# Raw slots, load order and a split carry in a hybrid decoder trunk

**Trace summary.** One profiled execution on the slowest core, in us unless ns is written; L12 is line 12 of the kernel. 1 busy time (PEld: TensorE's weight loads), 2 busy tenths in 40 slices (PEclk: granted clock), 3 DMA queues, 4 the chain that ended last, 5 costly groups with the idle time before them and its releaser, 6 DMA issues.

```text
span 287.8 us, 3858 instructions; the slowest of 8 cores (285.8 to 287.8 us)
## 1 busy us (share of the span) xinstructions
PE 272.6 (95%) x1424; PEld 226.0 (79%) x1424; DVE 182.7 (63%) x243; ACT 173.3 (60%) x242; POOL 43.9 (15%) x56
## 2 busy tenths in 40 slices
PE   6799999989999999999999999997999999999981
PEld 2588888669999999999979765775888888888850
DVE  4568315256831343337766945999997798868882
ACT  3476768563122463426747875768869687758762
POOL 6000000110023223222112220008101101011000
PEclk9999999999999999999999999999999999999997
DMA  7999797427402200020427899869999999999911
GB/s 151 296 329 328 273 293 259 148 73 219 149 0 73 75 0 2 0 73 9 137 78 208 286 296 303 297 216 282 335 266 322 347 346 343 323 298 332 332 57 73
DMA packets 17074, 59.18 MB, mean 206 GB/s; under 512 B 2320, under 2 KB 2448, under 8 KB 17056
## 3 DMA queue, kind: packets, MB, share of 16 engines
q1 hardware_dynamic: 17056, 58.94, 64.5%
HBM read 58.41 MB, written 0.52 MB: 205 GB/s over the span
## 4 chain that ended last, share of the span: by engine, by line
PE 77%; DMA 12%; DVE 4%; ACT 3%; POOL 1%; issue 1%; SPq 0%; ACTq 0%; DVEq 0%
PE psum L1092 18%; PE psum L993 14%; PE psum L1231 11%; DMA raw<-w_all 10%; PE psum L1254 7%; PE psum L1121 5%; PE psum L1159 4%; PE psum L1087 3%; PE psum L1135 3%; PE psum L1146 3%; PE psum L1177 2%; DMA x_raw<-xt 2%; PE psum L1015 2%; DVE rc_lo L717 2%; PE psum L1041 1%; POOL m_buf L516 1%
## 5 line engine op out<-in xcount | busy, mean ns | idle before, releaser
L717 DVE TENSOR_TENSOR rc_lo<-raw,rc_hi 128x1024 fp32r<-128x1024 f32 x49 | 58.9, 1240 | 11.6 <-ACT rc_hi L528 11.3
L717 DVE TENSOR_TENSOR rb_lo<-raw,rb_hi 128x1024 fp32r<-128x1024 f32 x39 | 46.9, 1221 | 21.0 <-ACT rb_hi L528 20.4
L528 ACT ACTIVATE rc_hi<-raw 128x1024 fp32r<-128x1024 f32 x49 | 50.1, 1058 | 8.8 <-DMA raw<-w_all 8.8
L1092 PE MATMUL psum<-xt_hl,rb_hi 128*128 128x352 f32 (+2 forms) x224 | 52.0, 318 | 1.3 <-DVE rb_lo L717 1.0
L528 ACT ACTIVATE rb_hi<-raw 128x1024 fp32r<-128x1024 f32 x39 | 40.5, 1056 | 14.6 <-PE psum L1092 10.7
L1092 PEld LDWEIGHTS psum<-xt_hl,rb_hi 128*128 128x128 f32 x224 | 37.9, 188 | 1.9 <-DVE rb_lo L717 1.4
L1092 PE MATMUL psum<-xt_hl,rb_lo 128*128 128x352 f32 (+2 forms) x112 | 35.3, 315 | 0.0
L993 PE MATMUL psum<-wv_hi,xt_hl 128*128 128x512 f32 x112 | 35.1, 393 | 0.1
L516 POOL TENSOR_TENSOR m_buf<-m_buf 128x512 f32<-128x512 f32 x8 | 13.2, 1648 | 85.0 <-ACT m_buf L687 85.0
L993 PEld LDWEIGHTS psum<-wv_hi,xt_hl 128*128 128x128 f32 x112 | 21.1, 188 | 5.2 <-issue 0.5
L993 PE MATMUL psum<-wv_lo,xt_hl 128*128 128x512 f32 x56 | 22.0, 392 | 0.0
(11 more groups left out here) (192 smaller groups left out, 537.8 us busy)
## 6 DMA issues: line engine op xcount, KB each, us to landing
raw<-w_all SPq DMA_DIRECT2D x91, 512.0 KB, 9.1
row<-x_rows SPq DMA_DIRECT2D x9, 512.0 KB, 6.4
x_raw<-xt SPq DMA_DIRECT2D x7, 520.0 KB, 11.8
x_tok<-x_rows SPq DMA_DIRECT2D x1, 512.0 KB, 4.7
g_final_b<-g_final SPq DMA_DIRECT2D x1, 512.0 KB, 9.6
out<-o_buf SPq DMA_DIRECT2D x2, 256.0 KB, 2.6
head<-head SPq DMA_DIRECT2D x1, 396.0 KB, 3.1
x_raw<-xt SPq DMA_DIRECT2D x1, 256.0 KB, 6.5
```

The source lines that it names most:

```text
L528: nc.scalar.activation(parts(n)[0], raw[raw_slot(n)][:], ACT.Copy).then_inc(hi_done, 1)
L717: nc.vector.tensor_tensor(lo, raw[raw_slot(n)][:], hi.bitcast(F32), ALU.subtract).then_inc(lo_done, 1)
L1092: ins = nc.tensor.matmul(dst, w, x, start=(k == 0 and i == 0), stop=(k == KT - 1 and i == len(passes) - 1))
```

**Timings so far.**

- times, three runs: 290.48, 298.4, 314.28 us; median 298.4
- profiled execution: time 289.5 us, span 287.8 us
- spans of the 8 cores: 285.8 to 287.8 us
- TensorE busy: 272.6 us (95%)
- VectorE, ScalarE, GpSimd busy: 182.7, 173.3, 43.9 us
- chain by engine: PE 77%, DMA 12%, DVE 4%, ACT 3%, POOL 1%
- HBM read: 58.41 MB, 205 GB/s over the span

**Reference program.**

```python
u = rms_norm(h, g_mix) @ w_in
c_b, c_c, c_x, p_in, q, k, v = jnp.split(u, SPLITS, axis=-1)
y_conv = c_b * causal_dwconv(c_c * c_x, w_conv)
y_pool = multiscale_pool(p_in, w_pool, pool_scale)
# stick-breaking attention, 8 heads of 64:
log_keep = jnp.where(mask, jax.nn.log_sigmoid(-z), 0.0)
between = lax.cumsum(log_keep, axis=3, reverse=True) - log_keep
a = jnp.where(mask, jnp.exp(jax.nn.log_sigmoid(z) + between), 0.0)
...
h = h + jnp.concatenate([y_conv, y_pool, y_attn], axis=-1) @ w_out
m = rms_norm(h, g_mlp) @ w_up
h = h + jnp.square(jax.nn.relu(m)) @ w_down
return rms_norm(h, g_final)[:, N_META:]
```

**Patch.** Raw slots 11 to 14 are new: three behind the old four, one in the last 4 KB of the attention scratch. From the first pool chunk on, chunks go round eight slots instead of four, and in the deep phase round fifteen instead of eleven. At the start the second x block waits for the head transfer, the small vector table is loaded last, and the gains for x come with the head. The low part of the first pool chunk is made ahead of the row copies. In attention group 0 VectorE splits the carry in `l_hi` and `l_lo` and the carry matmul becomes two fp32r ones; in group 1 it stays one fp32 matmul. `later` holds one group only, so it is zeroed again between the groups. GpSimd's clearing of the query tiles waits for the first value low part.

```diff
-HEAD_W = HEAD_G + 8
+HEAD_W = HEAD_G + D // P
...
-    later = at("later", [P, 2, 2, 2, PW], F32, o + 20480)
+    later = at("later", [P, 2, 2, PW], F32, o + 20480)
+    l_hi = at("l_hi", [P, 2, PW], F32R, o + 24576)
+    l_lo = at("l_lo", [P, 2, PW], F32R, o + 26624)
...
+    EXTRA = region(3 * CW * 4)
+    raw += [at(f"raw{i}", [P, CW], F32, EXTRA + (i - 11) * 4096) for i in range(11, 14)]
+    raw += [at("raw14", [P, CW], F32, AR + 28672)]
...
-    RAW_DEEP = (4, 5, 6, 0, 7, 8, 9, 10, 1, 2, 3)
+    RAW_RING = (11, 12, 13, 14, 0, 1, 2, 3)
+    RAW_DEEP = (4, 5, 6, 11, 12, 13, 14, 0, 1, 2, 7, 8, 9, 10, 3)
 
     def raw_slot(n):
-        return n % 4 if n < RAW_AT else RAW_DEEP[(n - RAW_AT) % len(RAW_DEEP)]
+        if n < POOL_AT:
+            return n % 4
+        return RAW_RING[(n - POOL_AT) % len(RAW_RING)] if n < RAW_AT else RAW_DEEP[(n - RAW_AT) % len(RAW_DEEP)]
...
-        return head[:, HEAD_G:HEAD_G + 1] if k == 0 else vec[:, G_MIX + k:G_MIX + k + 1]
+        return head[:, HEAD_G + k:HEAD_G + k + 1]
...
-                elif raw_slot(n) >= 4:
+                elif raw_slot(n) == 14:
+                    sp_eng.wait_ge(v_ready, NB + 1)
+                elif 4 <= raw_slot(n) < 11:
                     sp_eng.wait_ge(z_ready, NT if raw_slot(n) < 7 else SLOTS)
...
+            sp_eng.wait_ge(head_loaded, 16)
             load_x(FIRST)
-            sp_eng.dma_start(vec[:], vecs).then_inc(vec_loaded, 16)
             for j in range(1, V_CHUNKS):
                 load_chunk(j)
                 load_x(FIRST + 2 * j - 1)
                 load_x(FIRST + 2 * j)
+            sp_eng.dma_start(vec[:], vecs).then_inc(vec_loaded, 16)
...
+            pool.wait_ge(wv_lo_done, 1)
             for q in (q_hi, q_lo):
                 nc.gpsimd.memset(q[:].bitcast(F32), 0.0).then_inc(consts_made, 1)
...
                     if i == 0:
-                        pool.wait_ge(later_zero, 1)
+                        if t == NT:
+                            pool.wait_ge(s_ready, NT)
+                            nc.gpsimd.memset(later[:], 0.0).then_inc(later_zero, 1)
+                        pool.wait_ge(later_zero, g + 1)
                         pool.wait_ge(sp_made, t + 1)
                         if n:
                             pool.wait_ge(later_added, g * (NT - 1) + n)
                             pool.wait_ge(s_ready, t)
+                            pool.wait_ge(l_lo_made, min(t, NT) - 1)
...
             split_lo(Q_AT + 3)
+            split_lo(POOL_AT)
             for i, (bank, c0, w) in enumerate(ROW_CUTS):
                 dve.wait_ge(row_ready, 1)
                 nc.vector.tensor_copy(r_row[:, c0:c0 + w], psum[:, bank, 0:w]).then_inc(r_ready, 1)
-            for n in range(POOL_AT, POOL_AT + RING_B):
+            for n in range(POOL_AT + 1, POOL_AT + RING_B):
                 split_lo(n)
...
                 nc.vector.tensor_tensor(s_parts[1], v, s_parts[0].bitcast(F32), ALU.subtract).then_inc(sp_split, 1)
+                if t:
+                    o = 2 * OWN * (TILES[t][0] + 1)
+                    sums = later[:, t % 2, :, o:PW]
+                    dve.wait_ge(later_added, t)
+                    dve.wait_ge(s_ready, t)
+                    nc.vector.tensor_copy(l_hi[:, :, o:PW], sums).then_inc(l_hi_made, 1)
+                    dve.wait_ge(l_hi_made, t)
+                    nc.vector.tensor_tensor(l_lo[:, :, o:PW], sums, l_hi[:, :, o:PW].bitcast(F32), ALU.subtract).then_inc(l_lo_made, 1)
...
                 if t % NT:
-                    pe.wait_ge(later_added, t // NT * (NT - 1) + t % NT)
                     n = PW - 2 * OWN * (blocks[0] + 1)
-                    ins = nc.tensor.matmul(both(z, t, blocks[0])[:, :, width(blocks[0]) - n:], neg_one[:, 0:m].bitcast(F32),
-                                           later[:, t // NT, t % NT % 2, :, PW - n:], start=False, stop=True,
-                                           skip_group_check=True)
+                    if t < NT:
+                        pe.wait_ge(l_lo_made, t)
+                        ones_of, sums_of = neg_one[:, 0:m], (l_hi, l_lo)
+                    else:
+                        pe.wait_ge(later_added, t - 1)
+                        ones_of, sums_of = neg_one[:, 0:m].bitcast(F32), (later[:, t % NT % 2],)
+                    for s in sums_of:
+                        ins = nc.tensor.matmul(both(z, t, blocks[0])[:, :, width(blocks[0]) - n:], ones_of, s[:, :, PW - n:],
+                                               start=False, stop=True, skip_group_check=True)
```

More of the change, by code:

```diff
@@ L102, in trunk @@
     RAW = region(4 * CW * 4)
-    CONST = region(0)
     HI_LO = 2 * CW * 4
@@ L180, in trunk @@
     raw += [at(f"raw{i}", [P, CW], F32, KR + 2 * KHALF + (i - 7) * 4096) for i in range(7, 11)]
+    EXTRA = region(3 * CW * 4)
+    raw += [at(f"raw{i}", [P, CW], F32, EXTRA + (i - 11) * 4096) for i in range(11, 14)]
+    raw += [at("raw14", [P, CW], F32, AR + 28672)]
     ring_deep = ring_c + [ring_b[n % RING_B] for n in range(OUT_AT, DEEP_AT)]
     RING_DEEP = len(ring_deep)
-    cursor[0] = CONST
     def const(name, shape, dt):
@@ L362, in trunk @@
         later_zero, later_added, sp_hi_made = sem("later_zero"), sem("later_added"), sem("sp_hi_made")
+        l_hi_made, l_lo_made = sem("l_hi_made"), sem("l_lo_made")
         s_ready, a_made, a_used = sem("s_ready"), sem("a_made"), sem("a_used")
@@ L496, in add_later @@
                             pool.wait_ge(s_ready, t)
+                            pool.wait_ge(l_lo_made, min(t, NT) - 1)
                     else:
                         pool.wait_ge(pool_step, steps[0])
-                    old = later[:, g, n % 2 if i == 0 else (n + 1) % 2, :, o:PW]
-                    ins = nc.gpsimd.tensor_tensor(later[:, g, (n + 1) % 2, :, o:PW], old, src, ALU.add)
+                    old = later[:, n % 2 if i == 0 else (n + 1) % 2, :, o:PW]
+                    ins = nc.gpsimd.tensor_tensor(later[:, (n + 1) % 2, :, o:PW], old, src, ALU.add)
                     if i < len(TILES[t % NT]) - 1:
@@ L543, in _ @@
                     nc.scalar.activation(wv_hi[:, k, :], value_raw(k), ACT.Copy).then_inc(wv_hi_done, 1)
-                if k == 1:
-                    act.wait_ge(vec_loaded, 16)
                 for i, (kk, c0, w) in enumerate(X_PARTS):
@@ L558, in _ @@
             split_hi(5)
+            act.wait_ge(x_lo_done, len(X_PARTS))
             split_hi(6)
@@ L728, in _ @@
                     dve.wait_ge(wv_hi_done, k)
-                if k == 1:
-                    dve.wait_ge(vec_loaded, 16)
                 nc.vector.tensor_tensor(wv_lo[:, k, :], value_raw(k), wv_hi[:, k, :].bitcast(F32), ALU.subtract).then_inc(wv_lo_done, 1)
@@ L750, in _ @@
             nc.vector.memset(ones_bf[:], 1.0).then_inc(pad_made, 1)
+            dve.wait_ge(vec_loaded, 16)
             for i, column in enumerate((PAD0, PADM)):
@@ L1341 @@
         head[:, ATTN:HEAD_G] = xt[:, 0, :HEAD_X]
-        head[:, HEAD_G] = v[:, G_MIX]
+        head[:, HEAD_G:] = v[:, G_MIX:G_MIX + KT]
         in_maps.append({"head": head, "xt": xt,
```

**Estimate beforehand.** TensorE was taken to bound the kernel, 272.6 us busy in a span of 287.8. Terms 1.0 + 1.0 + 1.0 + 1.5 - 0.5 = 4.0 us off 289.5 gave 285.5 us, range 282.5 to 292.5.

**Effect.** Faster: a run takes 1.4% less time than it did.

| | before | after |
|---|---|---|
| median of 21 times, us | 292.99 | 290.04 |
| lowest, us | 290.48 | 285.66 |
| ratio after / before | | 0.986 [0.983, 0.989] |
| profiled execution, time us | 289.5 | 290.52 |
| spans of the 8 cores, us | 285.8 to 287.8 | 280.9 to 288.8 |

Core 4 is read in both profiles, since its granted clock was near 1.0 in both. The ratio stands for about 4.1 us. Core 4 gained more, 6.1 us. Both facts need explaining.

A forecast was written before the change was run, and what follows sets the result against it.

The forecast's parts named there:

- The carry: Attention group 0: six fp32 matmul calls, 2112 columns, become hi and lo pairs, about 1.7 against 1.0 ns per column; 1.5 us off TensorE.
- The pool split: First pool projection: splitting its chunk ahead of the row copies removes TensorE's 1.0 us wait for the low part.
- The opening: First weight pass: holding back the second x block shortens the 1.6 us wait for the first by about 1.0 us.
- The late MLP: Last down projections, 0.8 us wait behind DMA: four new slots let the queue run further ahead, saving about 1.0 us.
- New waits: Allowance of 0.5 us lost, as DVE gains twelve copies and a wait for the previous suffix sums in attention group 0.
- The stated way to be slower: Splits ahead in DVE's order make TensorE wait 1.5 us in each of six steps, start loses 2 us: 296.5 us; 0.06.

**Why the prediction was right, and where only by luck.**

The forecast was 4.0 us off, to 285.5 us, with 0.56 on a change within 2%. Measured were a ratio of 0.986 [0.983, 0.989], about 4.1 us, and a median of 290.04 us, inside the range of 282.5 to 292.5. The absolute number is lower than measured mostly because it starts from the profiled execution (289.5 us), while the 21 times of the kernel before have a median of 292.99.

The main cause of the gain on the slowest core, which is what the time counts, is TensorE work and waiting taken off ahead of the MLP: the split carry and the early split of the first pool chunk. With all of the change but the slots the slowest core took 286.6 us instead of 290.1, and the ratio was 0.989; the carry as the only change brought 287.9, the new opening and the pool split together 289.0. The slots took off another 0.9 us there (1.4 us as the only change). On cores at full clock they are worth 3.8 us as the only change and 4.1 us on top of the rest, because the weight stream set the end of the MLP before.

Term by term:

- **The carry, 1.5 us: right.** One fp32 matmul was to cost 1.7 ns per column and two fp32r ones 1.0. The six calls went from 3.66 to 2.05 us, and with the carry as the only change the kernel took 0.994 of the time.
- **The pool split, 1.0 us: right.** The wait of 1.0 us for the first pool chunk's low part is gone. In the kernel with only the new opening and this split, the first logits came 1.2 to 1.3 us sooner after the queries.
- **The opening, 1.0 us: wrong.** The step said that holding back the second x block would bring the first one sooner, provided that the next k step still finds its data. Over eight cores the value stage was done at 52.3 us with the change and 51.9 without: nothing gained. On core 4 the wait of 1.2 us before the second k step was traded for one of 1.3 us in the first; with only the new opening and the pool split, core 3 waited 2.3 us before the second k step, where no core had waited over 1.2 before. The 1.6 us from which the term was read were those of one core; on the others that wait was 0 to 0.9 us.
- **The late MLP, 1.0 us: mis-sized.** The mechanism, more room for the queue to run ahead, was right, and halving the transfer of eight chunks in place of new slots gave the same 4 us on a core at full clock. The size was read from a row of waits, 0.8 us, while the stage itself had 2.8 us to give on core 4 and 4.8 on a core without another wait (97.1 us before, 92.3 with the slots). The step that hid this is that the MLP eats 4 MB per 11 us, "as much as the DMA brings": 4.19 MB per 11.4 us is 367 GB/s, and the stream brought 332. Setting 48 matmuls at 0.23 us against the 13.07 us that they took would have shown it as well.
- **New waits, 0.5 us: none seen.** No wait of TensorE for the carry's low part is in the traces, and from the first logits to the first up projection the kernel took 82.7 us instead of 84.4 with the carry split.

How the sum came out: for what lies in front of the MLP it had 1.0 + 1.0 + 1.5 - 0.5 = 3.0 us, and on core 4 the first up projection came 3.0 us earlier, but as 1.3 us from the pool split and 1.7 from the carry. The opening's missing 1.0 us was made up by new waits that never came and by two terms a little low. That is luck. So is the 1.0 us for the late MLP, which is near the 0.9 us of the slowest core only because the rest of a larger gain was lost there.

That loss is what the sum left out: with the stream out of the way, a core pays for what lay beneath it. GpSimd's first square in the MLP takes 1.6, 3.9 or 5.05 us by core, holding TensorE for 0, 1.9 or 3.1 us, and after such a wait the granted clock fell to its lower level for a while on 28 of 43 cores, which cost about 1.7 us of work. Before, the MLP took 96.1 to 97.3 us whichever it was; with the slots alone 92.3 us without a wait, 94.5 with 1.9 us, and 97.3 with 3.1 us and the fall. The time is that of the slowest of eight cores, and in each of the eight profiles (before, after and six variants) one to four cores drew the longest square. Falls of the clock elsewhere count in full too: the slowest core with the slots alone also lost 1.6 us to one in the attention, and its mean clock of 0.986 is near the 0.985 that the slowest cores of the changed kernel had on average. So 7.3 us on cores at full clock (287.5 to 280.2) were worth 4.4 on the slowest (290.1 to 285.7).

The stated way to be slower, DVE's order making TensorE wait 1.5 us per tile, did not show at all.

The step from 0.989 to 0.986, the slots' worth on the slowest core, lies within the interval of the first. What shows the slots' effect is the cores at full clock, and how the spans depend on the clock: on the same chip 0.5 to 1.5 us per 1% in the four kernels without the new slots, and 3.9 to 4.1 in the two with them. Whether the whole 7.3 us would arrive with the first square moved off GpSimd wasn't tried.

**What to carry to other kernels.**

When TensorE and the weight stream need nearly the same time in a stage, measure the stage against the bare matmuls, not against the listed waits; what the stream holds back is the difference. Then ask what lies beneath the stream, since more buffers give the full gain only to cores on which nothing else is late, and a time over several cores takes the worst of them. Here a span that hardly followed the granted clock was a cheap sign that a stream set the end, and one that followed it a sign that TensorE did.

**What the runs showed of the hardware.**

- The stream saturated at about 332 GB/s per core with all eight cores reading (332 GB/s at a DMA share of 1.01 from 225 to 265 us on core 4 of before). The Trainium skill, HBM Reference, section Specifications (TRN2), gives about 358 GB/s per core as its share when both cores of a pair stream. The measured rate is 7% under that.
- The first of eight equal squares of 128x512 on GpSimd took 1.6, 3.9 or 5.05 us, the later ones mostly 1.0 to 2.3. It comes after 26 us in which GpSimd did nothing, in the same program on the same chip in one execution, different by core. VectorE's timeline goes with it. After the square's start, VectorE starts three more splits of 128x1024, usually 1.22 us long and 1.13 us apart. With the slots alone, the first of the three took 2.06 us on core 6 (square 1.64 us), the third on core 5 (square 3.90 us), and none on core 7 (square 5.05 us). These are the first on core 6 and the third on cores 5 and 7:

```profile
194.19 2.06 DVE L722 TENSOR_TENSOR rc_lo<-raw,rc_hi 128x1024 fp32r<-128x1024 f32 x1
```

```profile
196.50 2.06 DVE L722 TENSOR_TENSOR rc_lo<-raw,rc_hi 128x1024 fp32r<-128x1024 f32 x1
```

```profile
196.74 1.22 DVE L722 TENSOR_TENSOR rc_lo<-raw,rc_hi 128x1024 fp32r<-128x1024 f32 x1
```

  It is so on all 64 cores of the eight profiles: the first split takes 2.06 to 2.07 us on the 21 with a short square (the third too, beside the second square), the third alone on the 28 with 3.9 us, and none on the 15 with 5.05 us. This suggests that the square and the splits hold each other up, and that its length goes by which split it gets in beside. It is read from the timelines and not tested by a run without the splits; what decides between the three is open.
- On the same 64 cores, taken in stretches of 2 us from 190 to 216 us, the granted clock fell below 0.95 on none of the 21 on which TensorE didn't wait for the square, on 16 of the 28 with a wait of 1.9 to 2.0 us, and on 12 of the 15 with 3.1 us. So a wait of either length may or may not bring the clock down. In the changed kernel the MLP took 94.5 us on the cores with the shorter wait and no fall (2 and 4) and 96.1 to 96.2 us on those with a fall (0, 3, 5 and 6), so one fall costs 1.6 to 1.7 us.
